# Blocks of x in the first query quarter's memory, bounds and norms by products, and exact zeros added between expert slots

**Profiler page.** The page is one execution under the profiler, slowest core; times in us unless marked ns, Lnnn a source line. Parts: engine busy times, 40 slices in busy tenths (PEclk is TensorE's granted clock), DMA queues, the critical chain, the costliest instruction groups (busy, mean ns, idle before and its releaser), DMA issues.

```text
span 578.3 us, 5630 instructions; the slowest of 8 cores (572.2 to 578.3 us)
## 1 busy us (share of the span) xinstructions
PE 447.3 (77%) x1802; PEld 167.2 (29%) x1802; DVE 346.1 (60%) x832; ACT 225.6 (39%) x591; POOL 155.5 (27%) x139
## 2 busy tenths in 40 slices
PE   5799999999997999888776695754755765666574
PEld 2334544556532333322232241310210120110111
DVE  0264268637498678868683678387457537544333
ACT  0233723213537564364564343424232432422223
POOL 0100111011332433332242263533153233332410
PEclk9988989998998999998799896876595595555768
DMA  8999982239999899999999999999999999999993
GB/s 235 331 319 317 320 288 78 84 122 299 315 339 322 267 305 340 340 330 313 339 342 341 340 308 335 340 341 342 334 330 335 342 334 330 343 339 333 343 337 124
DMA packets 26956, 175.20 MB, mean 303 GB/s; under 512 B 3952, under 2 KB 3952, under 8 KB 9392
## 3 DMA queue, kind: packets, MB, share of 16 engines
q0 software_dynamic: 18720, 134.23, 69.2%
q1 hardware_dynamic: 8128, 40.49, 21.4%
q10 hardware_dynamic: 80, 0.13, 0.1%
HBM read 174.31 MB, written 0.52 MB: 302 GB/s over the span
## 4 chain that ended last, share of the span: by engine, by line
DMA 43%; PE 23%; DVE 15%; SPq 7%; ACT 6%; issue 3%; POOL 2%; POOLq 0%; DVEq 0%; ACTq 0%
DMA pool<-peer_uv,rows 30%; SPq L261 7%; DMA wout<-peer_uv,rows 6%; PE ps L1715 6%; DVE pool L769 4%; DMA xblk<-xT 4%; DMA pool<-peer_uv,apart 4%; PE ps L1418 3%; PE ps L1431 3%; PE ps L1672 2%; PE ps L1635 2%; PE ps L1504 1%; ACT L1205 1%; ACT diag L1202 1%; ACT wts L1199 1%
## 5 line engine op out<-in xcount | busy, mean ns | idle before, releaser
L1715 PE MATMUL ps<-pool,diag 128*64 128x512 f32 x384 | 124.2, 730 | 73.3 <-ACT diag L1202 72.7
L378 POOL DMA_INDIRECT pool<-peer_uv,rows x93 | 103.9, 1117 | 210.0 <-PE ps L1715 186.7
L1196 ACT ACTIVATE dots<-dots 128x1 f32<-128x1 f32 x128 | 25.9, 202 | 196.5 <-DVE pool L769 141.8
L769 DVE SCALAR_TENSOR_TENSOR pool<-pool,h 128x1024 f32<-128x1024 f32 x60 | 73.2, 1223 | 42.3 <-DMA pool<-peer_uv,rows 39.7
L1715 PE MATMUL ps<-wout,diag 128*64 128x512 f32 x128 | 55.0, 958 | 38.5 <-ACT diag L1202 38.5
L769 DVE SCALAR_TENSOR_TENSOR pool<-pool,xblk 128x1024 f32<-128x1024 f32 x36 | 44.1, 1225 | 49.0 <-DMA pool<-peer_uv,rows 47.4
L1418 PE MATMUL ps<-wzi,xblk 128*128 128x512 f32 x128 | 65.0, 644 | 7.1 <-DMA wzi<-w_z 7.0
L1715 PEld LDWEIGHTS ps<-pool,diag 128*64 128x64 f32 x384 | 22.3, 153 | 156.5 <-ACT diag L1202 134.8
L1431 PE MATMUL ps<-wzi,xblk 128*128 128x512 f32 x128 | 62.7, 622 | 4.0 <-DMA wzi<-w_i 3.3
L769 DVE SCALAR_TENSOR_TENSOR wout<-wout,xblk 128x1024 f32<-128x1024 f32 x28 | 34.3, 1225 | 38.6 <-DMA wout<-peer_uv,rows 38.6
L378 POOL DMA_INDIRECT wout<-peer_uv,rows x32 | 34.7, 1086 | 55.5 <-PE ps L1715 50.1
(11 more groups left out here) (272 smaller groups left out, 547.8 us busy)
## 6 DMA issues: line engine op xcount, KB each, us to landing
xblk<-xT SPq DMA_DIRECT2D x8, 512.0 KB, 10.3
wout<-x SPq DMA_DIRECT2D x8, 512.0 KB, 29.4
wout<-w_out SPq DMA_DIRECT2D x1, 4096.0 KB, 16.4
wzi<-w_query SPq DMA_DIRECT2D x2, 2048.0 KB, 15.0
wzi<-w_z SPq DMA_DIRECT2D x4, 512.0 KB, 8.1
wzi<-w_i SPq DMA_DIRECT2D x4, 512.0 KB, 15.4
pool<-w_q SPq DMA_DIRECT2D x1, 2048.0 KB, 25.5
pool<-w_gate SPq DMA_DIRECT2D x1, 2048.0 KB, 29.1
```

The costliest lines, as they stand in the source:

```text
L378: pool.indirect_dma_start(rings[BUFFER[s]], None, a["peer_uv"], bass.IndirectOffsetOnAxis(ap=at, axis=0)).then_inc(uv_in[BUFFER[s]], 16)
L769: v.scalar_tensor_tensor(u[BUFFER[n]], u[BUFFER[n]], 1.0, h2[g], ALU.mult, ALU.mult, accum_out=dots[:, n:n + 1]).then_inc(S["dot"], 1)
L1196: s.step(f(dots[:, n:n + 1], dots[:, n:n + 1], ACT.Gelu))
L1715: done = mm(bank(B_ACC[g])[half * T:(half + 1) * T], diag[:, n % DIAGS], vr[BUFFER[n]][:, half * HW:(half + 1) * HW], start=(m == 0), stop ...
```

**Starting point.**

| What | Before |
|---|---|
| Median of 3 runs | 578.2 us (577.48 to 579.87) |
| Profiled execution, its own time | 580.09 us |
| Span of its slowest core | 578.3 us |
| TensorE busy | 447.3 us (77%) |
| VectorE busy | 346.1 us (60%) |
| ScalarE busy | 225.6 us (39%) |
| DMA moved | 175.20 MB, mean 303 GB/s |
| of it by the gathers' queue | 134.23 MB |
| TensorE's longest wait for w_z | 7.0 us |
| DMA share of the chain that ended last | 43% |

**Computes.**

```python
h = _rmsnorm(x, norm1_g[l])
proj = h @ w_in[l]
# recurrence: log_f = logaddexp(log(lb), log1p(-lb) + log_sigmoid(z)); k = (1 - lb) * sigmoid(-z)
#             lb = cumsum(softmax(hg_lb_logits, axis=0))[l]; S_t = diag(f_t) S_{t-1} + k_t v_t^T
x = x + mixed @ w_out[l]
# experts: 8 heads x top 16 of 128*128 keys for each position
act = gelu(einsum('td,thkd->thk', xb, u[ib]))
y = einsum('thk,thkd->td', act * gb, v[ib])
return _rmsnorm(x + y, final_norm_g)
```

**Patch.** Six things are changed together. Blocks 2 and 3 of x are put in the memory of the first query quarter (`wq_a`), which is loaded after them. Block 1 of x is scaled by VectorE instead of GpSimd. The gate's lower bounds come in as a column for each head and are spread over the partitions by one product with ones instead of two broadcast loads. The inverse norms of the own rows are turned to both halves by a product with `pair` instead of four small DMAs. The loads and the programs of all engines are put in another order, and the 4 MB of `w_out` are loaded in two halves. And `nothing_added` adds an exact zero (the upper right quarter of the identity, as weights) to the sums of the first chunk's slots, 21 times.

```diff
-XBUF = [0, 1, 1, 0, 1, 0, 1, 0]
+        x_first = wq_a_mem[:].rearrange("p (n c t) -> p n c t", c=DC, t=P)
+        xb = [x2[:, 0], x2[:, 1], x_first[:, 0], x_first[:, 1], x2[:, 1], x2[:, 0], x2[:, 1], x2[:, 0]]
...
-            for k in range(2):
-                load(lb2[:, k, :], row(a["hg_lb_logits"][k], HW), L["lb_in"])
+            gains_in(lbc[:, 0:2].rearrange("p l h -> p (l h)"), "lb_logits", "lb_in")
...
+            output_weights_in(1)
+            keys_in(0, 12, "sk_in")
+            output_weights_in(0)
+            queries_in(1, 0, 6)
             queries_in(0)
...
+                if unit == 0:
+                    sp.wait_ge(S["z"], 4)
+                    sp.wait_ge(S["i"], 4)
...
+            def bounds_spread():
+                pe.wait_ge(S["lbd"], 2)
+                mm(bank(B_LB), ones[:], lb_diag, start=True, stop=True).then_inc(S["lbp"], 1)
+
+            def own_roots(g):
+                pe.wait_ge(S["ready"], 1 if g == 0 else len(BATCHES))
...
+                mm(bank(B_QT[0])[:, OWN_COL:OWN_COL + 1], pair[OWN], stat[OWN, 2, 4 * g:4 * g + 1], start=True, stop=True).then_inc(S["own"], 1)
...
+            def nothing_added(n):
+
+                for _ in range(n):
+                    for half in range(2):
+                        mm(bank(B_ACC[0])[half * T:(half + 1) * T], ident[OWN, 0:T], tables[OWN].rearrange("p n t -> p (n t)"), start=False, stop=False)
...
-            forgets(0, 0, 8)
-            values(0, 0, 4)
-            forgets(1, 0, 8)
-            values(0, 4, 8)
-            values(1, 0, 8)
+            forgets(0, 0, 4)
+            forgets(1, 0, 2)
+            forgets(0, 4, 8)
+            forgets(1, 2, 4)
+            values(0, 0, 2)
+            forgets(1, 4, 6)
+            values(0, 2, 8)
+            bounds_spread()
+            forgets(1, 6, 8)
+            values(1, 0, 4)
+            suffix(0)
+            forgets(2, 0, 6)
+            own_roots(0)
+            state_step(0)
...
+            window_projected(1, 0, 4)
             peer_scores(0)
+            normed_rows(0, 0, 1)
+            window_projected(1, 4, 16)
             peer_queries(1, 0, 4)
-            window_projected(1, 0, 16)
...
+            slots(23, 25)
+            nothing_added(1)
+            slot(25)
```

More of the change, by code:

```diff
@@ L168, in build @@
         gates_mem = sb("gates_mem", [P, DC * HW])
-        ez, rz, ff, acc, ffo, kk, vp, kd = (gates_mem[:, n * HW:(n + 1) * HW] for n in range(DC))
+        ez, rz, ff, lb_diag, ffo, kk, vp, kd = (gates_mem[:, n * HW:(n + 1) * HW] for n in range(DC))
         keys_early = 3 * 4 * NKEYS
@@ L261, in load, with projection_in @@
                 sp.dma_start(to, src).then_inc(done, 16)
[L263 to L266, removed]
+            def projection_in(k, part, n):
+                cs = slice(2 * n, 2 * n + 2)
+                load(wzi[:, k, cs], a["w_" + part][:, cs], L[f"w{part}{n}_in"])
             def x_block(n):
-                load(x2[:, XBUF[n]], a["xT"][ORDER[n]], x_in[n])
+                if n == 4:
+                    sp.wait_ge(S["z"], 2)
+                    sp.wait_ge(S["i"], 2)
+                elif n == 5:
+                    sp.wait_ge(S["z"], 1)
+                    sp.wait_ge(S["i"], 1)
+                    sp.wait_ge(S["part"], 1)
+                    sp.wait_ge(S["swkv"], 1)
+                elif n == 6:
+                    sp.wait_ge(S["z"], 5)
+                    sp.wait_ge(S["i"], 5)
+                    sp.wait_ge(S["part"], 2)
+                    sp.wait_ge(S["swkv"], 2)
+                elif n == 7:
+                    sp.wait_ge(S["z"], 6)
+                    sp.wait_ge(S["i"], 6)
+                load(xb[n], a["xT"][ORDER[n]], x_in[n])
@@ L299, in _ @@
+            squares_input(7)
+            squares_input(6)
             load(w_swkv, a["w_swkv"], L["swkv_in"])
[L300 to L305, removed]
-            queries_in(0)
[L307 to L310, removed]
@@ L351, in _ @@
[L351 to L356, removed]
+            own_x(1)
+            first_chunk_out()
+            second_chunk_out()
         @block.gpsimd
@@ L388, in half_gather, with rows_ready @@
                                         bass.IndirectOffsetOnAxis(ap=apart[:, half, m:m + 1], axis=0)).then_inc(v_in[m] if half else uv_in[BUFFER[s]], 16)
+            def rows_ready(s):
+                if s < 2:
+                    pool.wait_ge(S["rows"], s + 1)
+                elif s == TOPK // 2:
+                    pool.wait_ge(S["rows"], 3)
+                elif s > 0 and s % TOPK == 0:
+                    pool.wait_ge(S["rows"], s // TOPK + 3)
             pool.wait_ge(L["g1_in"], 16)
-            for n in range(1, 6):
+            for n in range(2, 6):
                 scale_x(n)
             for s in range(NHK - 2):
[L394 to L401, removed]
+                rows_ready(s)
                 gather(s)
@@ L440, in constants @@
                 v.memset(undo[:], float(np.log(LN_SCALE)))
[L441 to L456, removed]
+                v.memset(ones[:], 1.0)
             def keys_and_forget(n, step):
                 keys = kk_of(n)
-                if step == 1:
+                if step == 0:
+                    dve.wait_ge(S["ex"], n + 1)
+                    if n > 0 and is_own(n - 1):
+                        dve.wait_ge(S["logf"], n)
+                        dve.wait_ge(S["KT"], n // 4 + 1)
+                    s.step(v.scalar_tensor_tensor(ff[:], ez[:], 1.0, rz[:], ALU.add, ALU.mult))
+                elif step == 1:
                     if n == 5:
@@ L892, in _ @@
-            slot(23)
-            decayed_keys(5)
-            total_after(5)
+            slot(16)
+            choose(1, 15)
+            slots(17, 19)
+            decayed(1, 0)
+            slot(19)
+            chosen(2, 6, 10)
+            total_after(4)
+            chosen(2, 10, 12)
+            slot(20)
+            total_carried(5)
+            slots(21, 23)
+            scale_x(6)
+            decayed_keys(4)
+            choose(2, 12)
+            slot(23)
+            weights(1, 0)
@@ L895, in _ @@
+            slot(24)
+            choose(2, 15)
+            slot(25)
+            choose(2, 13)
+            slot(26)
             decayed(1, 1)
-            slot(24)
-            chosen(2, 10, 12)
-            slot(25)
-            chosen(2, 12, 15)
+            cap(6)
             scale_x(7)
-            slot(26)
-            cap(6)
-            weights(1, 1)
             slots(27, 29)
+            choose(3, 0)
             keys_and_forget(6, 0)
             keys_and_forget(6, 1)
+            slot(29)
@@ L907, in _ @@
+            choose(2, 14)
             keys_and_forget(6, 2)
+            weights(1, 1)
             keys_and_forget(6, 3)
             keys_and_forget(6, 4)
-            slot(29)
-            choose(2, 15)
-            slot(30)
-            chosen(3, 0, 2)
-            slot(31)
+            decayed_keys(5)
+            choose(3, 1)
+            slots(30, 32)
             cap(7)
+            choose(3, 2)
+            total_after(5)
+            chosen(3, 3, 6)
+            slots(32, 35)
             total_carried(6)
-            slot(32)
@@ L932, in _ @@
             total_carried(7)
             slot(37)
-            chosen(3, 5, 8)
-            slot(38)
+            decayed_keys(6)
+            slots(38, 40)
             total_after(7)
-            slot(39)
-            chosen(3, 8, 12)
             slot(40)
-            decayed_keys(7)
+            chosen(3, 8, 10)
             decayed(1, 3)
             slot(41)
-            chosen(3, 12, 15)
+            weights(1, 3)
             slot(42)
-            weights(1, 3)
+            choose(3, 10)
@@ new lines, in _ @@
+            slots(75, 78)
+            choose(5, 15)
+            slots(78, 88)
+            chosen(6, 0, 8)
+            slots(88, 91)
+            chosen(6, 8, 10)
+            choose(6, 15)
+            choose(6, 10)
+            slots(91, 93)
+            chosen(6, 11, 14)
+            slot(93)
+            choose(6, 14)
+            slots(94, 100)
+            first_chunk_finish()
+            chosen(7, 0, 2)
+            slots(100, 102)
+            chosen(7, 2, 8)
+            slots(102, 105)
@@ L1301, in _ @@
             slot(13)
-            peer_turned(3)
+            exps_and_logs()
+            exps(5)
             slot(14)
-            probs_turned(1)
-            slot(15)
             exps_and_logs()
@@ L1823, in _ @@
-            slot(13)
-            values(4, 2, 4)
-            slot(14)
+            forgets(5, 4, 6)
+            nothing_added(1)
+            peer_queries(3, 0, 4)
+            slots(9, 12)
+            nothing_added(1)
+            keys_turned(1)
+            forgets(5, 6, 8)
+            slot(12)
+            level_sums(1, 0)
+            nothing_added(1)
+            suffix(4)
+            slot(13)
+            probs_turned(1)
+            slot(14)
+            values(4, 2, 6)
+            slot(15)
@@ L1854, in _ @@
+            slot(25)
```

(35 more changed lines are left out.)

835 lines of the change are left out of this document (405 added, 430 removed).

**Estimate beforehand.** The prediction took the kernel as bound by its DMA engines from about 150 us and by TensorE in the front; 2 + 3 + 1.5 + 2.5 + 1 - 1 = 9 us gave 569 us, range 560 to 578.

**Outcome.** The kernel now needs 1.0% more time.

The changed kernel takes 584.94 us (median of 4 runs, 580.82 to 585.55) against 578.04 us for the kernel before in the same comparison (4 runs, 577.48 to 579.87). The ratio of the means, with a fifth execution of the changed kernel at 584.76 us, is 1.0101, 95% interval 1.0057 to 1.0145. It is slower by 1.0%, outside the range of 560 to 578 us.

The account below looks back on a forecast made before the run.

Parts of the forecast that it names:

- 2 us from x blocks that no longer wait for a buffer: Front: two x blocks freed from a buffer wait of 22.81 us of DMA in the chain; about 2 us counted.
- 3 us from a shorter wait for w_z: Front: two blocks under each quarter of the weights save some 3 us of the 7.0 us waited for w_z.
- 2.5 us because the third gather no longer waits behind a peer query: Gather start: window 1's projection goes ahead of peer query 1, so the third gather is 2 to 3 us less behind.
- 1.5 us from 0.5 MB less: Loads: gate bounds as a column instead of two broadcasts take 0.5 MB away, 1.5 us at 331 GB/s.
- 1 us of DMA idle time returned: 175 to 200 us: DMA share 0.89, 2.75 us idle, of which a better order may return 1 us.
- 1 us charged for the zero products: Slots: 21 zero products of about 1.0 us each, in TensorE's slack; 1 us charged as a loss.
- The rival that was named: Front: first query quarter loaded after block 3 and behind the second quarter; first gather 142 us, end 584 us; slower 0.09.

Follow-up runs that it names:

- both sources away: Changed kernel with block 0's natural load early, GpSimd's scaling of blocks 4 and 5 late, old order behind the first slots, no zero products; 1.0028 of the kernel before.

**Why the prediction was wrong.**

**The outcome and its cause.** The change was expected to bring the end from 578 to 569 us; it took 584.94 us against 578.04 (ratio 1.0101, 1.0057 to 1.0145). The main cause is that the two cores of a pair (0/1, 2/3, 4/5, 6/7) no longer end together. They lie 7.3 us apart on average in the changed kernel and 3.5 us before. All pair figures are of pairs whose mean span is under 583 us, unless said otherwise. The slowest core of an execution was at 582.2 us instead of 576.6, 5.6 us later, and 3.2 us of that are its distance from the mean of the eight cores (6.6 instead of 3.4 us). The other 2.4 us are the mean, which is the less certain part: it was 573.2 us in twelve executions of the kernel before on other chips, but 575.3 in its profiled one, against 575.1 to 576.0 in the five of the changed kernel. Two parts of the new order make the split, each enough by itself: the order of the front, and the order of slots and second-chunk work behind the first gather. With the changed front and the old order behind it the cores of a pair were 8.0 us apart. With the old front and the new order behind it they were 7.0 us apart over the five pairs under 583 us, and 5.8 over the eight pairs of the executions at 589.67 and 590.16 us. With the front repaired in two places and the new order behind it they were 6.7 us apart, and with the repaired front and the old order 3.4 us, at 1.0028 of the time before (0.9957 to 1.01); there five executions had a mean of the eight cores of 573.6 us and a slowest core at 577.0. The kernels with the new order of this comparison have the zero products and those with the old order don't; leaving them out of the changed kernel did not narrow its split (8.6 us), but their part in the order behind a repaired front wasn't separated.

**How the front does it.** The rows for block 0's norm came as tenth load instead of seventh, so ScalarE's first squares started at 19.76 us on core 4 and 23.06 us on its partner, against 15.99 and 15.22 before; over the pairs the starts were 1.6, 2.0, 3.3 and 3.5 us apart. And GpSimd scaled two x blocks in 4.20 us while VectorE made the gates: `gates_mem` operations that took 0.69 us alone took 1.76 and 2.27 us. The Trainium skill, "SBUF — State Buffer", section "SBUF: two separate sides", says that a GpSimd operation and a VectorE operation with two inputs in SBUF exclude each other for a whole instruction; these rows agree with that. The core of a pair with the later squares is also the one on which TensorE waits longer between 80 and 90 us. The windows of the changed kernel, core 3 and then its partner core 2:

```profile
80.00:90.00 10.00, 10.00 (x44) 5.22 (x43) 8.69 (x18) 4.18 (x7) 0.00 (x0) 1.00 0.60 206
90.00:100.00 10.00, 10.00 (x64) 4.79 (x63) 7.21 (x14) 2.23 (x4) 0.00 (x0) 1.00 0.01 2
```

```profile
80.00:90.00 10.00, 7.91 (x39) 4.26 (x37) 8.52 (x18) 2.51 (x6) 0.00 (x0) 1.00 0.88 311
90.00:100.00 10.00, 10.00 (x46) 4.65 (x46) 9.19 (x17) 4.52 (x8) 0.00 (x0) 0.83 0.00 2
```

In that stretch TensorE of core 2 waited 0.80 and 1.29 us for VectorE. It was then granted 0.83 of the clock over 90 to 100 us, where core 3 had 1.00. Its first gather went out at 139.2 us, that of core 3 at 134.0 us. Over the four pairs the first gathers were 3.7, 5.2, 4.9 and 4.1 us apart, against 1.0, 1.2, 1.7 and 0.6 before. The clock took part in this one pair only: on the cores of the other three it was the same within each pair.

With GpSimd's scaling of blocks 4 and 5 moved behind the gates, TensorE had no idle time in 80 to 90 us on any core, the first gather came at 131.9 us instead of 135.4 (medians), and the slower core of a pair ended at 576.5 us instead of 579.2, on another chip. With block 0's rows loaded early, and the scaling left where it was, one pair still had its first gathers 7.6 us apart, and the split stayed at 7.4 us. With both places mended the bytes moved by 150 us differed by 0.0 to 1.0 MB within a pair, where the changed kernel has 2.1 MB on average.

**How the order behind the first gather does it.** That this order widens the split is measured; the way it does so is read from traces and not proven. Slots stand in bunches between longer stretches of other work, and a gather waits for a slot to free its buffer. Among gathers 23 to 60 every core of the changed kernel has four to six gaps of 7.5 us or more, before the change none or one. In all kernels with the new order a core has four to seven, in all with the old order none to two. On core 2 the gathers between 262 and 282 us had gaps of 8.0 and 9.1 us:

```profile
262.98 1.31 POOL L435 DMA_INDIRECT pool<-peer_uv,rows  x1 [0.30 <-PE ps L1785]
270.99 0.94 POOL L435 DMA_INDIRECT pool<-peer_uv,rows  x1 [6.70 <-PE ps L1785]
272.27 1.51 POOL L435 DMA_INDIRECT pool<-peer_uv,rows  x1 [0.34 <-PE ps L1785]
281.32 1.44 POOL L435 DMA_INDIRECT pool<-peer_uv,rows  x1 [7.53 <-PE ps L1785]
```

The same core before, over the same stretch, had none above 5.4 us:

```profile
270.10 1.25 POOL L378 DMA_INDIRECT pool<-peer_uv,rows  x1 [2.79 <-PE ps L1715]
273.03 1.33 POOL L378 DMA_INDIRECT pool<-peer_uv,rows  x1 [1.67 <-PE ps L1715]
278.33 0.94 POOL L378 DMA_INDIRECT pool<-peer_uv,rows  x1 [3.97 <-PE ps L1715]
```

The core that is behind runs out of queued gathers, and its partner takes part of what it doesn't use. Windows of the changed kernel, core 2 (ended at 578.5 us) and its partner core 3 (571.4 us):

```profile
360.00:375.00 15.00, 14.40 (x78) 4.88 (x78) 10.37 (x20) 6.32 (x23) 7.87 (x6) 0.86 0.85 272
```

```profile
360.00:375.00 15.00, 14.29 (x90) 4.72 (x86) 6.57 (x14) 5.06 (x16) 10.03 (x9) 1.00 0.99 362
```

Core 2's DMA engines are idle for 15% of it while core 3 moves 362 GB/s. Both cores have the same gap of 10.8 to 10.9 us between two gathers and one of 7.0 us behind it; core 3 has them 7.6 us earlier, from 334.2 us on, and still moved 352 GB/s from 345 to 360 us. Together the two move 634 GB/s in this window, where the same pair moved 700 before the change, so a part of the idle time is lost to both. With an equal front and the new order, pairs that were at most 1.0 MB apart at 150 us were 1.1 to 3.8 MB apart at 330 us; before the change they were 0.3 to 1.3 MB apart there.

**The terms, one by one.**

- *2 us from x blocks that no longer wait for a buffer, and 3 us from a shorter wait for w_z: failed.* The first gather is at 135.4 us (median of the cores) instead of 134.4. The 7.0 us waited for w_z were misread: on every core before they were one wait ahead of the first products, 7.0 to 10.0 us long (mean 8.6), which no interleaving of later work can fill, and after the change the waits for w_z are 8.1 to 10.0 us (mean 9.0). What took back the rest of the front's gain is not separated; in 56 to 80 us the granted clock was 0.89 to 0.97, where six of the eight cores had 1.00 before, and TensorE waited for VectorE in 80 to 90 us.
- *2.5 us because the third gather no longer waits behind a peer query: right in its direction, too small in the wait and too large in its worth.* The third gather was 9.5 us behind the first and is 4.1 us behind it now, 5.4 us less and not 2 to 3. But the next gathers only fill the five buffers: the sixth, which waits for the first slot's products, went from 153.1 to 151.9 us (medians), so 1.2 us of it are left there.
- *1.5 us from 0.5 MB less: right as bytes* (175.20 to 174.69 MB). With 0.3 MB more moved by 150 us, an average core had 137.3 MB to go instead of 138.2. At 331 GB/s that is an estimated 2.5 us, in which the earlier gathers are included, and the next term used it up.
- *1 us of DMA idle time returned: right in its stretch, wrong in the sum.* In 180 to 210 us the mean idle time of the cores' DMA engines fell from 2.9 to 0.5 us. But it grew from 0.6 to 2.1 us in 240 to 270, from 0.3 to 1.9 in 300 to 330 and from 0.0 to 1.0 in 360 to 375: 4.1 us were given back, 1.7 more than were gained, so even the average core gained nothing.
- *1 us charged for the zero products: not contradicted, and too small to be seen.* They keep TensorE busy for 22.1 us, 21 times 1.05 us as forecast. Without them the pair's mean was 574.3 us, against 574.4 us in a kernel on the same chip that had them (and loaded block 0 early) and 575.6 us in the changed kernel on another chip.
- *The gain of the average core taken as the gain of the slowest: the step that decided the sign.* The sum had no term for the cores coming apart. It read one core's trace and gave all cores the same gain. Of the 16 us between the forecast 569 and the measured 584.94 us, 9 are forecast gains that no average of the cores shows; most of the rest are the 5.6 us by which the slowest core came later, 3.2 of spread and 2.4 of mean.

The rival that was named, the first query quarter loaded late so that the first gather moves to 142 us and the end to 584 us, wasn't what happened: the median first gather was at 135.4 us and the latest at 139.2 us, and TensorE shows no wait for that quarter. That its 584 us is close to the measured time is luck.

**What stays open.** The part of the loss that is in the mean, up to 2.4 us, is not explained: with both sources away an average core still had 574.4 us over its 35 pairs, 1.5 us above the kernel before (in its five fastest executions 573.6, 0.4 above), while the ratio's interval holds 1. Whether the rest of the change costs that is not settled, and no gain of it is shown: that kernel moved 1.1 MB more by 150 us than the kernel before, and 1.1 MB less between 150 and 330 us. Which piece of the order behind the first gather makes the split isn't known. Moving slots 51 and 52 ahead of two peer queries only moved a gap of 10.8 us two gathers on, where it was 12.4 to 14.2 us. A candidate that no run separates is ScalarE, on whose diagonals the slots' products wait. It loads its function tables 44 times in every kernel with the new order and 32 times in every one with the old, 56.4 us against 41.0, and all of the difference lies behind the first gather. Nor is it known why the old front with the new order lost more (589.67 and 590.16 us). Most of that loss is in the mean of its cores, 582.9 us, 9.7 above the kernel before, with gaps of 14 to 17 us between two gathers near 260 us on every core. So the order behind the first gather can cost the mean as well as the split. That a pair shares memory bandwidth is, in these runs, inferred from the rates alone.

**What to carry to other kernels.**

When the time is the slowest core's and cores share bandwidth, compare the spread of the cores, pair by pair, ahead of looking for lost time in one core's chain: here more than half of what the slowest core lost was its distance from the mean. In a stage bound by DMA, spread the work that frees buffers evenly: here the same gaps of 10.8 and 7.0 us between gathers cost the core ahead nothing, and on the one behind they went with DMA engines idle for 15% of a window, of which the partner used a part. Look where a gap goes when you remove it. And keep GpSimd's long elementwise operations away from VectorE's operations on which TensorE waits.

**What the runs showed of the hardware.**

- A core moves more while its partner moves less: 272 and 362 GB/s (634 together), 188 and 426 (614), and 260 and 383 (643) in a trace without zero products, where most windows have 320 to 345 on each core. The partner doesn't take all of it: where both are fed, a pair moves some 660 to 690. The Trainium skill, "HBM Reference", section "Specifications (TRN2)", gives about 716 GB/s for the two cores of a pair together and says that a core streaming alone measures above its half; the 426 GB/s beside a partner at 188 are above that half too, and over long stretches at 330 to 345 GB/s a core these kernels held some 660 to 690 a pair.
- Short waits were followed by half the clock in some places: after 2.75 us a pair of products took 2.04 us instead of 1.10, and after waits of 1.50 and 0.69 us 2.05 instead of 1.10. In others they weren't: core 5 of the changed kernel was idle for 2.6 of 10 us from 80 us on and was granted 1.00 there and in the next 20 us.
- The mean granted clock rose from 0.826 to 0.844 before to 0.859 to 0.867 after, and the kernel became slower: in this one the clock is not what sets the end. Without the zero products it was 0.818 to 0.856.
- A VectorE operation of 128x512 float32 with two inputs in SBUF took 0.69 us alone and 2.27 us beside GpSimd's product of 128x1024.
